# VectorE takes a sparse event's outputs behind both maps' logits, in a two-layer transformer kernel

**Profiler page.** The page is one execution under the profiler, slowest core; times in us unless marked ns, Lnnn a source line. Parts: engine busy times, 40 slices in busy tenths (PEclk is TensorE's granted clock), DMA queues, the critical chain, the costliest instruction groups (busy, mean ns, idle before and its releaser), DMA issues.

```text
span 2534.4 us, 31471 instructions
## 1 busy us (share of the span) xinstructions
PE 2403.1 (95%) x12119; PEld 1944.2 (77%) x12119; DVE 1491.6 (59%) x2500; ACT 944.3 (37%) x1762; POOL 688.5 (27%) x389
## 2 busy tenths in 40 slices
PE   8999968889999999999999989888989999999998
PEld 6678857777887777778887866666868888888887
DVE  3588998762766777753239037775476555544225
ACT  3467836661223232222113225553433233332112
POOL 3022210001135445542223211012224444442220
PEclk9999978999999999999999999998989999999999
DMA  5026441224215455454222210001332222233233
GB/s 173 9 64 195 161 156 56 96 66 147 103 56 154 154 158 158 146 202 166 91 100 75 75 42 18 26 18 67 100 94 73 84 75 92 84 133 117 100 108 116
DMA packets 216860, 260.00 MB, mean 103 GB/s; under 512 B 16364, under 2 KB 145916, under 8 KB 216712
## 3 DMA queue, kind: packets, MB, share of 16 engines
q1 hardware_dynamic: 216712, 258.00, 31.0%
HBM read 198.14 MB, written 59.82 MB: 102 GB/s over the span
## 4 chain that ended last, share of the span: by engine, by line
PE 55%; DVE 8%; DMA 2%; ACT 1%; issue 1%; POOL 1%; POOLq 0%; SPq 0%; DVEq 0%; ACTq 0%
PE bank L545 8%; PE bank L546 8%; PE bank L547 8%; PE bank L1878 7%; PE bank L1879 7%; PE bank L1880 7%; DVE rest L2498 3%; PE bank L521 2%; PE bank L523 2%; PE bank L522 2%; DMA early<-in_w_cond 1%; DVE took L2503 1%; DVE macc L1675 1%; POOL wl L502 1%; PE bank L2426 1%
## 5 line engine op out<-in xcount | busy, mean ns | idle before, releaser
L502 POOL TENSOR_TENSOR wl<-raw,wh 128x1024 fp32r<-128x1024 f32 x117 | 296.5, 2550 | 1338.8 <-ACT wh L485 1318.8
L545 PE MATMUL bank<-wh,yh 128*128 128x512 f32 x768 | 301.6, 393 | 3.7 <-POOL wl L502 1.7
L546 PE MATMUL bank<-wl,yh 128*128 128x512 f32 x768 | 299.5, 390 | 0.0
L547 PE MATMUL bank<-wh,yl 128*128 128x512 f32 x768 | 299.5, 390 | 0.0
L485 ACT ACTIVATE wh<-raw 128x1024 fp32r<-128x1024 f32 x117 | 123.2, 1057 | 311.0 <-PE bank L547 292.1
L497 POOL TENSOR_TENSOR wl<-res,wh 128x512 fp32r<-128x512 f32 x144 | 198.4, 1400 | 147.0 <-ACT wh L482 126.7
L1878 PE MATMUL bank<-yh,wh 128*128 128x512 f32 x576 | 225.2, 391 | 0.0
L1880 PE MATMUL bank<-yh,wl 128*128 128x512 f32 x576 | 224.1, 389 | 0.0
L1879 PE MATMUL bank<-yl,wh 128*128 128x512 f32 x576 | 224.1, 389 | 0.0
L497 POOL TENSOR_TENSOR wl<-raw,wh 128x512 fp32r<-128x512 f32 x108 | 156.3, 1461 | 232.1 <-ACT wh L482 232.1
L2077 DVE TENSOR_TENSOR res<-bank,res 128x512 f32<-128x512 f32 x96 | 65.6, 690 | 192.2 <-PE bank L547 192.2
(11 more groups left out here) (343 smaller groups left out, 5395.9 us busy)
## 6 DMA issues: line engine op xcount, KB each, us to landing
early<-in_w_cond SPq DMA_DIRECT2D x96, 256.0 KB, 3.0
raw<-in_w_gu SPq DMA_DIRECT2D x44, 512.0 KB, 4.2
raw<-in_w_down SPq DMA_DIRECT2D x44, 512.0 KB, 3.6
raw<-in_w_in SPq DMA_DIRECT2D x40, 512.0 KB, 4.1
qk_d<-res SPq DMA_DIRECT2D x36, 512.0 KB, 4.2
raw<-in_w_gate SPq DMA_DIRECT2D x22, 512.0 KB, 4.1
raw<-in_w_up SPq DMA_DIRECT2D x22, 512.0 KB, 4.3
res<-in_x SPq DMA_DIRECT2D x16, 512.0 KB, 10.0
```

What stands on the lines that cost most here:

```text
L502: pool.i.tensor_tensor(wl[n % NU][:, :], raw_of(u)[:, :], wh[n % NU][:, :].bitcast(F32), ALU.subtract).then_inc(*po.up(("wl", u)))
L545: pe.i.matmul(bank[:, 0:wide], xa, h[:, c:c + wide], start=k == 0, stop=False)
L546: pe.i.matmul(bank[:, 0:wide], xa, l[:, c:c + wide], start=False, stop=False)
L547: last = pe.i.matmul(bank[:, 0:wide], xb_, h[:, c:c + wide], start=False, stop=k == nk - 1)
```

**Timings so far.**

| what | value |
|---|---|
| median of 3 runs | 2539.69 us (2534.55 to 2541.43) |
| the profiled execution | 2536.39 us, span 2534.4 us |
| mean granted TensorE clock | 0.976 |
| TensorE matmul busy | 2403.1 us, 95% |
| VectorE busy | 1491.6 us, 59% |
| ScalarE busy | 944.3 us, 37% |
| in 404 to 460 us (dense and sparse in turn) | TensorE 50.14, VectorE 38.70, ScalarE 39.76 of 56 us |
| in 512 to 560 us (in turn, then sparse alone) | TensorE 40.63, VectorE 31.09, ScalarE 31.86 of 48 us |
| VectorE's sparse outputs, L1410 | 16 of them, 287 to 292 ns each, from 407.7 to 566.8 us |

**Task.**

```
def diff_attention(q, k, v, ...):            # dense, two maps a head
    logits = q.k * scale - slope * dist, keys of later chunks masked
    p = softmax(logits)
    attn = p[:, :, 0] - lam * p[:, :, 1]
    return attn @ v                          # then an rms norm

def dsa_attention(q, k, v, qi, ki, wi):      # sparse
    score = sum_h wi * relu(qi.ki);  sel = top_k(score, 256)
    logits = q.k[sel] * scale - slope * dist
    return softmax(logits) @ v[sel]
```

**Modification.** In VectorE's walk the outputs of the sparse event t-4 are taken after the logits of both maps of event t, where they were taken between map 0 and map 1. No other engine's order changes.

```diff
@@ dve_attend
             for t in range(N_PLACES):
                 if t < N_EVENT:
                     dve_logits(t, 0)
+                    dve_logits(t, 1)
                 u = lagging(t, 4, "c")
                 if u is not None:
                     dve_outputs(u)
-                if t < N_EVENT:
-                    dve_logits(t, 1)
                 u = lagging(t, 1)
                 if u is not None:
                     dve_sums(u)
```

**Estimate beforehand.** The prediction took TensorE to be close to the bound in the attention stretch. It summed 3.5 us from waits for copies and 0.5 us from waits for VectorE to 4 us off 2539.69, about 2536 us, range 2529 to 2543.

**Effect.** Change in run time: -0.36%.

| what | before | after |
|---|---|---|
| median, first timing | 2536.09 us (5 runs) | 2528.50 us (5 runs) |
| ratio, 95% interval | 1 | 0.9964 (0.9949 to 0.9979) |
| median, timed again | 2538.97 us (17 runs) | 2531.59 us (8 runs) |
| ratio, 95% interval | 1 | 0.9972 (0.9962 to 0.9983) |
| span of the profiled execution | 2534.4 us | 2528.0 us |

A forecast was written before the change was run, and what follows sets the result against it.

The forecast's parts named there:

- the first path of the delay: At one attention place: VectorE idles, map 1's exponential starts late, ScalarE's copies queue behind it, TensorE's next weighing waits 1.52 us.
- only TensorE's waits count, not VectorE's: Attention: VectorE loses 12.6 us at nine of twelve places, but the gain is only what TensorE stops waiting.
- 3.5 of the 4.7 us that TensorE waited for ScalarE's copies: Attention, four TensorE waits: 3.5 us of 4.7 come back, the longest, 2.2 us, only by 1.03 us.
- half a microsecond for VectorE's logits and banks: Attention, six TensorE waits of 7.6 us for VectorE's logits or statistics: mostly dense events, so 0.5 us counted back.
- The way to the other side: Twelve attention places: later outputs hold the transposes' bank, at 1.5 us each, near 2548 us; slower by over 0.3%: 0.06.

The follow-up runs named there:

- the run made for it: The kernel before, with 4, 3, 10 and 16 extra TensorE matmuls meant to fill its four waits for the copies; 2546.25 us beside 2538.97, ratio 1.0030.

**Why the kernel got faster, and why the forecast was too small.**

The prediction was 2536 us, 4 us off, most likely within 0.3%, with a range down to 2529. Measured were 2528.5 us against 2536.1, and in a second timing 2531.6 against 2539.0: 0.36 and 0.28% faster (intervals 0.21 to 0.51 and 0.17 to 0.38%). The direction and the first path of the delay held, the sum was too small, and the time of the first timing fell just outside the range.

Stretches of the traces are measured here from event to event (counted from 0), each event by the start of VectorE's reciprocal of its sums. The order can matter in two groups of places: 13 to 27, which shows between events 15 and 26, and 41 to 47.

**The main cause** is that TensorE, the busiest engine (50.1 of the 56 us from 404 to 460 us), no longer stands still for consequences of VectorE's idle time. VectorE had stopped between the two maps' logits, for up to 3.0 us, until TensorE had weighed a sparse event four places back, and map 1's logits waited behind that. With only this order changed, the eleven events from 15 to 26 take 46.5 to 46.6 us; with the old order they take 50.6 us, or 51.8 to 51.9 where the clock fell. The last group, events 41 to 47, takes 24.2 to 24.7 us instead of 26.1 to 26.6. At the full clock that is 4.0 us and, by the trace compared with, 1.4 to 2.0 us, together 5.4 to 6.0 us. Changing only the first group of places gave a ratio of 0.9987 (0.9974 to 1.0000), only the last 0.9982 (0.9972 to 0.9992); their product is 0.9969.

**Right: only TensorE's waits count, not VectorE's.** VectorE's idle time ahead of the outputs fell from 12.6 us in nine waits to 6.5 us in four. That what was won is close to that difference of 6.1 us is chance: with ScalarE's order changed instead, VectorE idled 12.8 us, no less than before, and events 23 to 26 still fell from 16.4 to 14.8 us.

**Right: 3.5 of the 4.7 us that TensorE waited for ScalarE's copies.** It fell to 1.0 us, so 3.7 came back, the longest wait going from 2.22 to 1.02 us. The path was the one forecast: with ScalarE's copies put ahead of map 1's late exponential and VectorE left alone, that wait vanished whole. One detail was looser than it sounded, as the prediction had TensorE wait for the copies themselves: 33 extra matmuls that read no copied data and only write the output's bank waited just as long (0.55, 0.38, 1.52, 2.22 us). TensorE was waiting for a PSUM bank to be emptied, not for the probabilities. ScalarE takes its work in the order of the program: copies whose transposes were done at 451.25 us stood behind an exponential that started 2.17 us late, at 451.48 us, and began at 452.62 us. By the Trainium skill, "TensorE: Matmul & The Clock Gate", table at its head, ScalarE's queue is strictly first in, first out. The three times of this trace agree.

**Wrong: half a microsecond for VectorE's logits and banks.** This is the step of the sum that failed. TensorE's waits of 7.6 us for VectorE were taken for VectorE working through dense events, and for the two largest, 4.1 and 2.4 us, that was nearly so: they are still 3.8 and 2.4. The small ones behind sparse outputs were not. Place by place, TensorE's starts in the second trace of the changed kernel pull ahead of those of the first trace of before by 0.27 and 0.27 us at two places, by 0.37 us where a weight load had been held, by 0.23 us at the wait of 4.1 us, by 0.27 us in the last group, and by 0.05 to 0.07 us more than the wait itself at three of the waits for copies. Two of these steps, before and then changed (PEld is TensorE's loading of weights, DVE is VectorE):

```profile
427.51 0.50 PE L1296 MATMUL bank<-kh,qh 64*128 64x512 f32 x2 [0.56 <-DVE st L1321]
...
470.00 0.21 PEld L1296 LDWEIGHTS bank<-kh,qh 64*128 64x128 f32 x2 [0.37 <-DVE st L1338]
```

```profile
425.12 0.50 PE L1296 MATMUL bank<-kh,qh 64*128 64x512 f32 x2 [0.29 <-DVE st L1321]
...
464.64 0.19 PEld L1296 LDWEIGHTS bank<-kh,qh 64*128 64x128 f32 x2
```

That is 1.6 us where 0.5 was counted. Against the kernel in which only the first group was changed, a wait for ScalarE's scaled output is shorter by another 0.32 us in the last group; against the two traces of the kernel before it is not. What 5.4 to 6.0 less 3.7 leaves is 1.7 to 2.3 us. The list of matmul waits shows 0.9 of it (7.6 to 6.7 us for VectorE): a row of 0.20 us stood for 0.27, and some of these delays, as that of the weight load, had no row there. With the copies out of the way but VectorE's order unchanged, this second path took over: waits of 0.50 and 0.18 us for VectorE stood where 0.55 and 0.40 us for the copies had been, and events 15 to 23 took 34.25 us, no less than before.

**Not in the sum: the clock.** Around the wait of 1.52 us, two of three executions that have it in this form had the granted clock at 0.79 in the 8 us that hold the wait's end and what follows, part of the time at 1.2 GHz; events 23 to 26 then took 17.95 and 17.97 us instead of 16.37, so 1.6 us more. All three traces with the new order there kept 1.00 and took 15.43 us each. With this, what is won inside the attention comes to between 5.4 and 7.6 us. By the Trainium skill, same page, section "What's actually happening", the clock is set by a monitor of TensorE's activity whose windows run free of the kernel. The traces fit that: the same program had low stretches at different places in two executions, and the same gap cost clock in two of three. That the new order avoids them by leaving no gap is argued from these six traces, not shown by a test of its own; the run made for it could not fill the gaps.

**Not in the sum either: what follows the attention.** From event 47 to the end the two traces of before take 1984.3 and 1982.5 us and the two of the changed kernel 1985.8 us each, and the two with one group changed 1991.0 and 1994.6 us. Part of what was won may be given back there: right behind the attention TensorE's waits for the load of the mixed heads are 3.4 and 2.4 us before and 5.1 and 3.5 us after. So that the 7.1 us of the better measured ratio lie between 5.4 and 7.6 does not prove the account complete. Nor is it shown what makes the first timing's 9.1 us larger than 7.1; the intervals overlap.

**The way to the other side did not come.** Outputs taken later were feared to hold a bank that transposes need. In the new order the outputs delayed TensorE once, by 0.2 us of weight load. The price set on it was also a wrong sum: 1.5 us at each of twelve places is 18 us and would have ended near 2558 us, not 2548.

**The range** was 14 us wide around a sum that was 3 to 4 us short. Before was 2539.69 us by the median of three runs, 2536.09 of five and 2538.97 of seventeen, so a forecast in absolute time carries 2 to 3 us of that too: the 7.6 us between the medians of the first timing, taken off the 2539.69 us from which the sum started, end at 2532.1 us, inside the range. The base thus decided on which side of the bound of 2529 us the time fell; the gain was still nearly twice the 4 us forecast, by the step named above and by the clock.

**What to carry to other kernels.**

When an in-order engine has one operation in the middle of its work that waits for the present step of the busiest engine, put independent work of that step ahead of it, and look where its lateness travels: here by ScalarE's queue and by PSUM banks, and with ScalarE's copies moved alone nothing was gained in the eight events (15 to 23) where the path by the banks stood ready behind them. Rows of small waits on the bottleneck undercount: subtract starts of the same instructions in two traces to see each step. An effect of 0.3% needs that too, as two executions of one program were already 1.9 us apart at event 16, with low stretches of the clock at different places.

**What the runs showed of the hardware.**

- Two executions of the same program differed by 1.0 us at one event (10 to 11) and by 1.9 us up to event 16, as low stretches of the clock fell elsewhere; the steps between events at equal clock repeat to 0.01 us (15.43, 15.43, 15.43).
- 14 records of float32 matmuls of 128 columns took 1.83 us at the full clock and 2.24 us where part of them ran at 1.2 GHz; 8 records of transposes took 1.04 and 1.92 us.
- 33 extra matmuls of 128 float32 columns lengthened the stretches that they stood in by 7.0 us, 0.21 us each.
- A low stretch of the clock does not always cost time: events 26 to 41 took 54.17 to 54.20 us in seven traces, with a mean granted clock of 0.87 in four of them and 0.91 in three; VectorE was busy for 49.6 us of the 54.2.
